# Zero rows only behind each expert's last row, expert casts placed at other points, and the second norm shifted by one step

### What does this kernel compute?

```python
def _layer(x, mod, lp, lambda_init, rope, ctx_k, ctx_v):
    shift1, scale1, gate1, shift2, scale2, gate2 = [mod[:, i] for i in range(ADA_CHUNKS)]
    h = _modulate(_rmsnorm(x, lp['norm1_g']), shift1, scale1)
    z = h @ lp['w_in']                                  # q | k | v | pooling channels | gate logits
    q, k, v, p, gl = jnp.split(z, [ATTN_W, 2 * ATTN_W, 3 * ATTN_W, 3 * ATTN_W + POOL_W], axis=-1)
    ...
    o = _diff_attention(q, k_all, v_all, lam)           # latent tokens also read 512 cached keys
    o = _rmsnorm(o, lp['subln_g']) * (1.0 - lambda_init)
    attn_out = o.reshape(B, N, ATTN_W) @ lp['w_br_attn']
    pool_out = _pool_mixer(p, lp['pool_w'], lp['pool_scale']) @ lp['w_br_pool']
    merged = g[..., 0, :] * attn_out + g[..., 1, :] * pool_out      # g = sigmoid(gl + b_gate)
    x = x + gate1[:, None, :] * (merged @ lp['w_out'])
    h2 = _modulate(_rmsnorm(x, lp['norm2_g']), shift2, scale2)
    x = x + gate2[:, None, :] * _hier_moe(h2, lp)       # router: top-1 of 4 groups, top-2 of its 4 experts
    return x, k, v
```

### Which lines change?

Five things. (1) The zeros: instead of 512 rows of each expert's 2048 slots before the first attention, 32 rows behind each expert's last token are written after the last router, by four indirect DMAs with indices worked out from the counts; an expert's region grows to 2080 rows, and a block without tokens is read from a tensor `zrow` of 8 zero rows. (2) The 42 casts are issued at other points, as in the table. (3) In the output stage the second norm's product and the transposes behind it come one step later, and the order within a step changes. (4) `modrows` is written by one DMA of whole rows, after a transpose on TensorE with the values split in three bf16 parts. (5) The router's steps start one step later.

| casts issued in | before | after |
|---|---|---|
| first attention | 0 | 5 |
| first merge | 7 | 4 |
| first output stage | 0 | 4 |
| second q and k projections | 0 | 6 |
| second v projection and pooling | 8 | 3 |
| second attention | 24 | 16 |
| second merge | 3 | 4 |

```diff
-    def zero_slots():
-        z = xst[0][:].bitcast(I32)[:, 0:520]
-        S.memset('dve', z, 0)
-        for e in range(16):
-            S.dma('sp', h2slot[e * 2048:e * 2048 + 512, :].rearrange("(p r) c -> p r c", p=128),
-                  z.rearrange("p (o c) -> p o c", o=1).to_broadcast([128, 4, 520]), 'zf', kout=[('zf', e)])
...
             S.cp('dve', cnt[:], PS[7][:, 64:80])
             S.cp('dve', cnti[:, 0:16], cnt[:])
+            zc = rb_(4)
+            S.tt('dve', zc, cnt[:].rearrange("p (q k) -> p q k", q=4), bc(dtab[:, 89:93], [128, 4, 4]), ALU.mult)
+            zs = rb_(1)[:, :, 0]
+            S.red(zs, zc, ALU.add)
+            S.tt('dve', zidx[:], zs, dtab[:, 85:89], ALU.add)
+            for q in range(4):
+                S.add('pool', (lambda e_, q=q: e_.indirect_dma_start(
+                    out=h2slot[:, :], out_offset=bass.IndirectOffsetOnAxis(ap=zidx[:, q:q + 1].bitcast(U32), axis=0),
+                    in_=zt, in_offset=None)), [zidx[:, q:q + 1], zt], (), (), [('h2z', q)], dma='zf')
...
+            S.memset('dve', zt, 0)
+            S.dma('sp', zrow[:, :], zt[0:8, :], 'zr', kout=[('h2z', 4)])
...
+        def mid(s_):
+            if p == 0 and s_ in C_AT:
+                conv(*convs.pop(0), after=())
...
-        for s_ in range(10):
+        for s_ in range(11):
+            if 0 <= s_ - 2 < 8:
+                HB(s_ - 2)
             if s_ < 8:
                 MM(s_)
...
-            if 0 <= s_ - 1 < 8:
-                TR(s_ - 1)
+            if 0 <= s_ - 2 < 8:
+                TR(s_ - 2)
+            if s_ < 8:
+                PM(s_)
+            mid(s_)
...
-            if 0 <= s_ - 2 < 8:
-                RT(s_ - 2)
+            if 0 <= s_ - 3 < 8:
+                RT(s_ - 3)
...
-                        S.dma('sp', modrows[j, 0, :].rearrange("(c p) -> p c", p=128), a2T2[:, :, j], 'mro',
-                              slow=True, kout=[('modrows', j, 0)])
-                        S.dma('sp', modrows[j, 1, :].rearrange("(c p) -> p c", p=128), modT2[:, 24:32, j], 'mro',
-                              slow=True, kout=[('modrows', j, 1)])
+                    mod_rows()
+
+        def mod_rows():
...
+            for i in range(3):
+                S.mm(PS[4][0:32, 0:128], parts[i], ident[:], i == 0, i == 2)
+            S.cp('dve', lam_t[0:32, :], PS[4][0:32, 0:128])
+            S.dma('sp', modrows.rearrange("j k (c q) -> (j k c) q", q=128), lam_t[0:32, :], 'mro', kout=[('modrows', 0, 0)])
...
         def qk_E3(n):
+            if p == 1 and n % 6 == 1:
+                conv(*convs.pop(0), after=())
...
-            if p == 1:
+            if p == 1 and g in (0, 1, 2):
                 conv(*convs.pop(0), after=[ix])
...
-                if p == 1 and tile % 4 == 3:
-                    conv(*convs.pop(0), after=[ix])
...
-        if p == 0:
-            zero_slots()
...
-            if p == 1 and n % 8 == 2 and convs:
+            if n % (6 if p == 0 else 12) == 2:
                 conv(*convs.pop(0), after=[ix])
...
-                if convs and (2 * ng + blk < 7 or p == 1):
+                if 2 * ng + blk >= (4 if p == 0 else 4):
                     conv(*convs.pop(0), after=[ix])
...
+    C_AT = (1, 3, 5, 7)
...
-                r0 = s.e * 2048 + j * 128
+                r0 = s.e * 2080 + j * 128
...
+                    out=HI[b][0:n, :], in_=zrow[:, :] if n == 8 else h2slot[r0:r0 + n, :])) for n in ns],
```

More of the change, by code:

```diff
@@ L391, in build_program @@
     ewb = dscr("ewb", [14, 6, 128, 2048], BF16)
-    h2slot = dscr("h2slot", [16 * 2048, 520], I32)
+    h2slot = dscr("h2slot", [16 * 2080, 520], I32)
+    zrow = dscr("zrow", [8, 520], I32)
     y = dout("y", (4096, 1024))
@@ L465, in build_program @@
     effi = A("effi", [128, 8], I32)
+    zidx = A("zidx", [128, 4], I32)
     pfc = A("pfc", [128, 8], F32)
@@ L519, in build_program @@
     hbx = KR[:].bitcast(F32)[:, 0:4160].rearrange("p (t c) -> p t c", t=8)[:, :, 512:520]
-    def zero_slots():
-        z = xst[0][:].bitcast(I32)[:, 0:520]
-        S.memset('dve', z, 0)
-        for e in range(16):
-            S.dma('sp', h2slot[e * 2048:e * 2048 + 512, :].rearrange("(p r) c -> p r c", p=128),
-                  z.rearrange("p (o c) -> p o c", o=1).to_broadcast([128, 4, 520]), 'zf', kout=[('zf', e)])
+    zt = SCR[:].rearrange("p j k m -> p (j k m)").bitcast(I32)[:, 0:520]
     S.act(scT2[:], sc32, AF.Silu)
@@ L691, in router @@
                     in_=hb8i[:, t, :], in_offset=None)),
-                    [s12i[:, p, k, t:t + 1], hb8i[:, t, :]], (), [('zf', e_) for e_ in range(16)], [('h2s', p, t, k)],
+                    [s12i[:, p, k, t:t + 1], hb8i[:, t, :]], (), (), [('h2s', p, t, k)],
                     dma=('sct', t))
@@ L715, in out_norm2 @@
         if p == 1:
+            S.memset('dve', zt, 0)
+            S.dma('sp', zrow[:, :], zt[0:8, :], 'zr', kout=[('h2z', 4)])
+        if p == 1:
             for i in range(NDIR):
@@ L732, in MM, with PM, HB @@
             rms_stat(t, 1)
-            S.tt('pool', PL[:, (t % 2) * 1024:(t % 2 + 1) * 1024], xs, xst[0][:], ALU.mult)
             S.dma('sp', y[p * 1024 + t * 128: p * 1024 + (t + 1) * 128, :], xs, ('x1o', t), kout=[('y', p, t)])
+        def PM(t):
+            S.tt('pool', PL[:, (t % 2) * 1024:(t % 2 + 1) * 1024], x1[:, t, :], xst[0][:], ALU.mult)
+        def HB(t):
+            S.stt(hb8[:, t, 0:1024], PL[:, (t % 2) * 1024:(t % 2 + 1) * 1024], rstd[:, t:t + 1], xst[1][:], ALU.mult, ALU.add)
         def TR(t):
-            S.stt(hb8[:, t, 0:1024], PL[:, (t % 2) * 1024:(t % 2 + 1) * 1024], rstd[:, t:t + 1], xst[1][:], ALU.mult, ALU.add)
             bv = PSb[4 + t % 2].rearrange("p (k s) -> p k s", k=8)
@@ L752, in out_norm2 @@
                     W.release(j_)
-            if 0 <= s_ - 1 < 8:
-                TR(s_ - 1)
+            if 0 <= s_ - 2 < 8:
[3 more added lines that the diff above has]
+            mid(s_)
             if p == 1 and s_ == 8:
                 L_bf(2)
-            if 0 <= s_ - 2 < 8:
-                RT(s_ - 2)
-            if s_ == 5:
+            if 0 <= s_ - 3 < 8:
+                RT(s_ - 3)
+            if s_ == 6:
                 r0 = router(p, 0)
-            if 5 <= s_ <= 8:
+            if 6 <= s_ <= 9:
                 next(r0)
-            if s_ == 8:
+            if s_ == 9:
                 for _ in r0:
@@ L845, in ada_fill @@
                         S.stt(a2T2[:, :, j], modT2[:, 32:40, j], 1.0, n2gT, ALU.add, ALU.mult)
-                        S.dma('sp', modrows[j, 0, :].rearrange("(c p) -> p c", p=128), a2T2[:, :, j], 'mro',
-                              slow=True, kout=[('modrows', j, 0)])
-                        S.dma('sp', modrows[j, 1, :].rearrange("(c p) -> p c", p=128), modT2[:, 24:32, j], 'mro',
-                              slow=True, kout=[('modrows', j, 1)])
+                    mod_rows()
+        def mod_rows():
+            m32, r32 = dmy[:, 0:32], dmy[:, 32:64]
+            m4 = m32.rearrange("p (j k c) -> p j k c", j=2, k=2)
+            S.cp('dve', m4[:, :, 0, :], a2T2[:].rearrange("p c j -> p j c"))
+            S.cp('dve', m4[:, :, 1, :], modT2[:, 24:32, :].rearrange("p c j -> p j c"))
+            parts = [vldm[:].bitcast(BF16)[:, 32 * i:32 * i + 32] for i in range(3)]
+            S.cp('dve', parts[0], m32)
+            S.tt('dve', r32, m32, parts[0], ALU.subtract)
+            S.cp('dve', parts[1], r32)
+            S.tt('dve', r32, r32, parts[1], ALU.subtract)
+            S.cp('dve', parts[2], r32)
+            for i in range(3):
+                S.mm(PS[4][0:32, 0:128], parts[i], ident[:], i == 0, i == 2)
+            S.cp('dve', lam_t[0:32, :], PS[4][0:32, 0:128])
+            S.dma('sp', modrows.rearrange("j k (c q) -> (j k c) q", q=128), lam_t[0:32, :], 'mro', kout=[('modrows', 0, 0)])
         def qk_E1(n):
@@ L1121, in run_pass @@
         xload(p)
-        mrk = [('modrows', j, k) for j in range(2) for k in range(2)]
+        mrk = [('modrows', 0, 0)]
         for k in range(2):
@@ L1225, in moe @@
         h2keys = [('h2s', p_, t_, k_) for p_ in range(2) for t_ in range(8) for k_ in range(2)]
+        h2keys += [('h2z', q) for q in range(5)]
         ykeys = [('y', p_, t_) for p_ in range(2) for t_ in range(8)]
@@ L1274, in hs_load @@
                 b = s.hs[j]
-                r0 = s.e * 2048 + j * 128
+                r0 = s.e * 2080 + j * 128
                 S.region, ns = rows(s, j)
-                S.add('sp', [(lambda e, n=n, b=b, r0=r0: e.dma_start(out=HI[b][0:n, :], in_=h2slot[r0:r0 + n, :])) for n in ns],
+                S.add('sp', [(lambda e, n=n, b=b, r0=r0: e.dma_start(
+                    out=HI[b][0:n, :], in_=zrow[:, :] if n == 8 else h2slot[r0:r0 + n, :])) for n in ns],
                       (), [HI[b]], h2keys, dma=('hs', b))
@@ L1444, in moe @@
         eb = ra(NBK)
-        S.ts('dve', eb, et, 2048.0, None, ALU.mult, None)
+        S.ts('dve', eb, et, 2080.0, None, ALU.mult, None)
         S.tt('dve', rows, rows, l3(eb, [128, NBK, 4]), ALU.add)
@@ L1550 @@
```

(5 more changed lines are left out.)

### What did one profiled run look like?

The page is one execution under the profiler, slowest core; times in us unless marked ns, Lnnn a source line. Parts: engine busy times, 40 slices in busy tenths (PEclk is TensorE's granted clock), DMA queues, the critical chain, the costliest instruction groups (busy, mean ns, idle before and its releaser), DMA issues.

```text
span 1565.3 us, 24850 instructions; the slowest of 8 cores (1525.9 to 1565.3 us)
## 1 busy us (share of the span) xinstructions
PE 1081.1 (69%) x7791; PEld 594.3 (38%) x7791; DVE 615.0 (39%) x1403; ACT 618.5 (40%) x988; POOL 531.2 (34%) x445
## 2 busy tenths in 40 slices
PE   0398976875466358789998899007762769687895
PEld 0244444432122133344555554003321445454563
DVE  0255456311034456742323332001344535464564
ACT  1257576311022244437988872001221323233341
POOL 2046024532044567823213324001544212321342
PEclk9999886888676567989999999558875889999898
DMA  9969799999994795339999999999575898998862
GB/s 219 155 88 178 157 89 46 226 222 193 194 150 101 171 180 81 56 52 116 123 111 110 111 127 167 122 113 142 96 164 201 244 267 196 231 285 182 250 116 48
DMA packets 134490, 237.94 MB, mean 152 GB/s; under 512 B 16916, under 2 KB 76308, under 8 KB 133784
## 3 DMA queue, kind: packets, MB, share of 16 engines
q0 software_dynamic: 92224, 126.21, 61.9%
q1 hardware_dynamic: 31016, 65.37, 16.4%
q10 hardware_dynamic: 11056, 44.04, 8.6%
HBM read 273.17 MB, written 105.28 MB: 242 GB/s over the span
## 4 chain that ended last, share of the span: by engine, by line
PE 49%; DMA 12%; another core or an unknown queue 10%; issue 9%; DVE 9%; POOL 6%; ACT 3%; POOLq 1%; DVEq 0%; ACTq 0%; SPq 0%
PE psall L130 30%; PE psall L128 7%; DMA y<-screp,effi 7%; PE psall L1315 5%; PE psall L133 3%; DMA ring<-w_ada 3%; POOL ACC L153 3%; PE psall L1341 3%; DMA ring<-w_br_pool 2%; DVE PL L153 2%; DVE KR L163 1%; DVE PL L1347 1%; POOL PL L153 1%; DVE PL L163 1%
## 5 line engine op out<-in xcount | busy, mean ns | idle before, releaser
L150 ACT ACTIVATE PL<-psall 128x1024 bf16<-128x1024 f32 x224 | 211.8, 1057 | 24.8 <-PE psall L130 23.7
L130 PE MATMUL psall<-ring,hT 128*128 128x512 bf16 x768 | 186.1, 394 | 0.0
L128 PE MATMUL psall<-X,PL 128*128 128x129 bf16 x1792 | 154.4, 231 | 27.8 <-issue 13.6
L153 DVE TENSOR_TENSOR PL<-psall,PL 128x512 f32<-128x512 f32 x64 | 44.0, 691 | 281.4 <-PE psall L130 278.0
L150 ACT ACTIVATE PL<-psall,cpkb 128x512 bf16<-128x512 f32 x64 | 43.5, 687 | 271.3 <-PE psall L130 271.3
L130 PE MATMUL psall<-hT,ring 128*128 128x512 bf16 x640 | 149.8, 388 | 0.4 <-ACT ACC L173 0.4
L128 PEld LDWEIGHTS psall<-X,PL 128*128 128x128 bf16 x1792 | 110.5, 102 | 86.0 <-issue 83.8
L130 PE MATMUL psall<-mixT,ring 128*128 128x512 bf16 x128 | 35.4, 402 | 134.0 <-DMA ring<-w_br_pool 134.0
L1352 POOL DMA_INDIRECT y<-PL,effi x32 | 48.6, 1517 | 232.2 <-DVE xst L1347 108.9
L153 POOL TENSOR_TENSOR ACC<-PL 128x512 bf16<-128x512 f32 x32 | 40.3, 1263 | 245.4 <-DVE PL L153 245.3
L130 PEld LDWEIGHTS psall<-ring,hT 128*128 128x128 bf16 x768 | 75.0, 101 | 82.9 <-issue 18.5
(11 more groups left out here) (189 smaller groups left out, 1970.8 us busy)
## 6 DMA issues: line engine op xcount, KB each, us to landing
h2slot<-xst SPq DMA_DIRECT2D x16, 1040.0 KB, 35.0
X<-x SPq DMA_DIRECT2D x32, 512.0 KB, 11.0
ring<-w_in POOLq DMA_DIRECT2D x14, 1024.0 KB, 18.9
ewb<-ew_gate POOLq DMA_DIRECT2D x14, 1024.0 KB, 83.7
ewb<-ew_up POOLq DMA_DIRECT2D x14, 1024.0 KB, 83.5
ewb<-ew_down POOLq DMA_DIRECT2D x28, 512.0 KB, 83.6
ring<-w_ada POOLq DMA_DIRECT2D x12, 1024.0 KB, 39.1
ACC<-ewb ACTq DMA_DIRECT2D x5, 2048.0 KB, 24.4
```

Source lines behind the costliest of these rows:

```text
L128: return self.add('pe', lambda e: e.matmul(out, lhsT, rhs, start=start, stop=stop, skip_group_check=True), [lhsT, rhs], [out])
L130: return self.add('pe', lambda e: e.matmul(out, lhsT, rhs, start=start, stop=stop), [lhsT, rhs], [out])
L150: return self.add('act', lambda e: e.activation(out, in_, func, **kw), ins, outs)
L153: return self.add(eng, lambda e: e.tensor_tensor(out, in0, in1, op), [in0, in1], [out])
```

### What were the times without the change?

| | before |
|---|---|
| median of 3 executions | 1569.59 us (1560.78 to 1588.36) |
| profiled execution, time | 1567.05 us |
| profiled execution, span of the slowest core (core 3) | 1565.3 us (cores 1525.9 to 1565.3) |
| PE busy, share of the span | 1081.1 us, 69% |
| VectorE, ScalarE, GpSimd busy | 615.0, 618.5, 531.2 us |
| granted TensorE clock, mean of core 3 | 0.850 of full speed |
| queue of the GpSimd DMAs | 92224 packets, 126.21 MB, 61.9% of 16 engines |
| queue of the SyncE DMAs | 31016 packets, 65.37 MB, 16.4% of 16 engines |
| zeros to h2slot | 16 DMAs of 1040 KB, median 35.0 us to landing |
| casts to ewb | 14 + 14 of 1024 KB and 28 of 512 KB, median about 83.6 us to landing |
| scatter to y (`DMA_INDIRECT` on GpSimd) | 32, mean 1517 ns of one |

### What was predicted before the run?

Where the change acts, TensorE was taken to wait, for weights sharing the casts' GpSimd queue with transfer engines full, and for the norm. 83 + 60 + 30 - 8 - 12 = 153 us, from 1569.6 to about 1417 us, range 1385 to 1465.

### Did it help?

The edit saved 10.3% of the run time.

| | before | after |
|---|---|---|
| median of 4 executions each | 1578.97 us (1560.78 to 1612.18) | 1407.4 us (1396.59 to 1467.35) |
| ratio after / before | | 0.8969, 95% interval 0.8857 to 0.9081 |
| span of the slowest core | 1565.3 us (core 3) | 1405.5 us (core 4) |
| PE busy | 1081.1 us, 69% | 1050.9 us, 75% |
| bytes moved by the core's DMAs | 237.94 MB | 221.60 MB |

The kernel is 10.3% faster, and 1407.4 us lies inside the predicted 1385 to 1465 us. The ratio is not the quotient of the two medians: it leaves out disturbed executions, such as the one of 1467.35 us, in which the cores 4 to 7 had a granted clock of only 0.79 to 0.80 in place of the 0.89 to 0.90 of the others.

A forecast was written before the change was run, and what follows sets the result against it.

The forecast's parts named there:

- the 83.5 us of that wait: Second merge, after the second attention: TensorE's 83.5 us standstill for weights would nearly all vanish; counted as 83 us.
- two pieces of the chain of waits: First merge: TensorE was said to stand still for weights for 33.0 us and then 40.6 us.
- 60 us of 74: First merge: about 60 of the 74 us of weight waits would go.
- The discount of 14 us: First merge: only about 60 of 74 us gained, as nine casts are issued near it instead of seven.
- both burdens: Ahead of the first merge: 17 MB of zero writes removed, single-element modrows stores replaced by one of whole rows.
- The norm one step later: Output stages: removes most of the 39.7 us transposes wait; about 30 us gained, net of one more step per pass.
- Casts beside the x load and the weight loads: Casts beside the second pass's x load and beside weight loads would add about 12 us.
- The index scatters with their VectorE operations: Ahead of the experts: four index scatters at 1.5 us each, with a few small VectorE operations, would add 8 us.
- The way to a loss: 15 casts moved early each delay weight loads 11 to 12 us, some 170 us; about 1585 us; chance of slower 0.03.

### Why was the prediction right, and where it was off?

**The main cause.** The largest gain is the placement of the 42 casts of expert weights, and it shows in the second merge (gates and branch projections of the second pass). Before, 24 casts were issued in the second attention, one in eight steps, and the transfer engines were full (share 1.00); what the GpSimd queue had not drained stood ahead of the weight loads of the merge, which share it. On core 4 a cast issued as that attention began took 73.9 us to land, the last ones 116 us, and the merge's `w_br_pool` loads 104.0 us. That merge took 181.9 us, of which PE on core 4 worked 98.9 us; with 16 casts, one in twelve steps, it takes 99.8 us, and the same loads land in 8.5 us. With only the casts put back to their old points, and everything else of the change kept, the merge took 176.7 us with a wait of 79.8 us for `ring<-w_br_pool`, and the kernel 1471.89 us, 0.949 of the kernel before in place of 0.897: about half of the whole gain. The prediction took the 83.5 us of that wait as the term, nearly all of it; the merge became 82.1 us shorter. Where the prediction speaks of the 24 casts alone, the queue says a little more: it was already 73.9 us deep when the attention began, from casts and loads issued ahead of it, against 40.3 us in the changed kernel. No run moved the two groups of casts apart. Twenty casts in the attention, four more than in the change, still left the merge at 99.8 us.

**The first merge: right in cause, too large in size.** The prediction counted two pieces of the chain of waits, 33.0 and 40.6 us, as time in which PE stands still, and took 60 us of 74 as the gain. Measured: 52.3 us. The step that was mis-sized is the reading of the first piece. A DMA piece of the chain is as long as the transfer that was followed back, not as PE's idle time. At its end PE had been idle for 9.9 us, as the timeline of the kernel before on core 3 shows (start, us, what, idle before):

```profile
347.92 1.86 PE L130 MATMUL psall<-mixT,ring 128*128 128x512 bf16 x4 [9.86 <-DMA ring<-w_br_pool]
...
414.38 1.87 PE L130 MATMUL psall<-mixT,ring 128*128 128x512 bf16 x4 [40.71 <-DMA ring<-w_br_pool]
```

PE's real wait there was 9.9 + 40.7 = 50.6 us, which also stands in the list of waits: 134.0 us in all less the 83.5 us of the second merge. The gain was all of that. The discount of 14 us for nine casts near this merge in place of seven was unneeded: with the casts alone at the old points it took 109.7 us, and 108.3 us with the new ones.

**What had filled the first merge's queues** was two things that only together cost the whole. With the zeros alone back the merge was 18 us longer, with the element-wise modrows stores alone 14 us, with both 57 us. The merge has room, and the trace of core 4 shows how much: the first `w_br_pool` load took 41.4 us to land with the zeros back and PE waited 17.0 us for it, 34.6 us and 10.1 us with the stores back. Both times PE came for it 24 us after its issue; in the changed kernel it lands in 10.4 us. The first burden mostly uses up that room. With both back the two such loads took 64.2 and 82.8 us, and PE waited 39.8 and 16.9 us. The prediction named both burdens but gave them one sum, and whether both had to go it did not ask: removing only one of them would have left 14 or 18 us of the 57 in place. The element-wise stores are small in bytes (4 times 4 KB), yet the window around them has a DMA share of 1.17 at 70 GB/s, against 1.13 at 147 GB/s with one store of whole rows. They are stores of 4 B elements: with them back, core 4 moved 16732 packets under 512 B in place of 12588. The Trainium skill, page "DMA: Bandwidth & Descriptors", section Specifications, gives 512 B as the least size of a transfer at full rate. The trace agrees: about as many bytes in all, and half the rate around the small ones.

**The norm one step later** was forecast at 30 us net from the 39.7 us in which transposes waited for its product. The two output stages became shorter by 25.9 and 18.3 us, more than that together, and the waits for the product on core 4 fell from 39.2 to 15.3 us. But putting the old order back cost only 20 us of mean span, so this term was 10 us too large. Two things make up the difference. First, with the old order back the first output stage took 80.1 us, not the 87.8 us of the kernel before: 7.7 of the 25.9 us are not the norm's. PE had waited 8.2 us there for `ring<-w_out` before, does not in the changed kernel, and with the casts alone at their old points waited 8.9 us again, in a stage of 69.4 us for 61.9; with the zeros alone back the stage took 68.0 us. That part belongs to what the transfers ahead of `w_out` carry, not to the norm. Second, with the old order back the stretch behind each stage was 11.9 and 5.0 us shorter. For the first stretch, up to the second pass's projections, the cause is shown: the four casts issued in the stage need their time whatever the stage's length, and when the stage is short they run on beside the load of x for the second pass. With these casts moved away, x landed in a median of 11.1 us in place of 35.2 us and the stretch fell from 42.5 to 29.7 us. The second stretch, up to the experts, looks alike on core 4: the last scatter ahead of them took 9.3 us to land in the changed kernel and 2.7 us with the longer output stage of the old order, 6.6 of the 8.5 us between the two stretches there. No run isolates it.

**The two costs.** Casts beside the x load and the weight loads were forecast at 12 us; the stretch between the passes grew by 12.7 us. That the sizes agree does not mean that the four casts behind it cost the kernel 12 us: moved into the second attention they gave the stretch back and made the attention 10 us longer, and the kernel took as long as with the change as it is (ratio 0.898 for 0.897). The index scatters with their VectorE operations were forecast at 8 us; the stretch ahead of the experts grew by 10.2 us, from 32.9 to 43.1 us. With the norm's old order in place it took 38.1 us, and the four scatters are the main thing that then differs there: 5 us. On core 4 of the changed kernel they are issued from 1028.9 to 1032.7 us, and the last takes 9.3 us to land, where the last token scatter before took 3.5 us, by the two chains (start, us, what), after and then before, both on core 4:

```profile
1032.71 9.33 DMA h2slot<-screp,zidx
```

```profile
1196.40 3.47 DMA h2slot<-KR,s12i
```

**The way to a loss** was that 15 casts moved early would each hold up the weights behind it by 11 to 12 us, some 170 us in all. (That size does not follow from one cast per eight steps: 24 casts in an attention of 203.4 us are issued every 8.5 us. On core 4 they landed about every 10.5 us.) The first pass up to the end of its attention has five casts more and took 1.1 us longer; the second pass's projections and pooling have nine in place of eight, six of them now in the q and k part that had none, and took 0.7 us longer. Those stages had idle transfer time: the DMA share of the second pass's q, k and v stage on core 4 was 0.61 before and is 1.03 after, with the same length. Only the stage with four of the casts, the first output stage, was followed by a longer stretch.

**What the prediction left out** is the second attention, 6.9 us shorter with 16 casts than with 24, and the 7.7 us of the first output stage. In sum 83 + 60 + 30 - 8 - 12 = 153 us were forecast, and the mean span fell by 157.5 us. The main term and the causes were right; that the sum is so near is partly luck, since the first merge (8 us) and the norm (10 us) were put too high by about as much as these two were left out.

### What carries over to other kernels?

When background transfers share a queue with loads that the main path waits for, place them where the transfer engines have idle time, and watch what is left in the queue at the end of a stage: the same 42 casts at other points were worth about half of a 10% gain. Test what you moved in the stage where it lands and in the stage after it; four casts in a short stage came back as a slower load of x, and in the attention as 10 us of attention. Size a wait from the engine's own idle time, not from the length of a transfer in the chain, and expect two burdens on one slack to cost less alone than together.

### What did the runs show of the hardware?

- Two queues of different engines slow each other when the transfer engines are full: the SyncE load of x, 8 times 512 KB, landed in a median of 35.2 us beside four casts of the GpSimd queue and in 11.1 us without them. The Trainium skill, page "DMA: Bandwidth & Descriptors", section "Queues, rings and completion order", says that each DMA engine takes turns between its queues packet by packet. The trace agrees: from 445.5 to 482.9 us, while x was landing on core 4 of the changed kernel, the GpSimd queue moved 1177 packets and the SyncE queue 1183.
- The second attention, in which PE waits for no transfer, is longer with more casts in it: 196.5 us with 16 (DMA share 0.90 on core 4), 206.5 us with 20 (1.04), 205.8 us with 24 (1.04), 203.4 us with 24 in the kernel before (1.00). The other runs with 16 took 193.4 to 195.4 us. Of the 10.0 us between 16 and 20 casts, 3.3 us are PE's busy time and the rest its idle time, as means of the eight cores. The busy time goes with the granted clock (178.7 us at 0.98 and 183.7 us at 0.95 on core 4), and that clock is not set by the transfers alone: with the element-wise stores back, core 4 had 0.95 and 183.4 us at a share of 0.86. What links the attention's length to the casts, the transfers or the work of issuing them on GpSimd, was not tried and stays open.
